# First feed-forward begun on half of its contraction, with the modulation as columns

### What does this kernel compute?

```python
sc = jax.nn.silu(c)
mod = (sc @ ada_w[l] + ada_b[l])[:, None, :]          # 9 rows of 1024
(sh1, sc1, g1, sh2, sc2, g2, sh3, sc3, g3) = jnp.split(mod, N_MOD, axis=-1)

y = rmsnorm(h, ffn1_pre_g[l]) * (1.0 + sc1) + sh1     # h is the input x
y = (silu(y @ w_gate) * (y @ w_up)) @ w_down           # 1024 -> 2816 -> 1024
h = h + 0.5 * g1 * rmsnorm(y, ffn1_post_g[l])
...                                                    # mixers, a second feed-forward, an expert layer
```

### Which lines change?

The order of the four modulation tiles becomes scale half, shift half, scale half, shift half. The input is normed and transposed without the modulation (`xT`); the modulation is summed straight into columns (one column per 128 outputs), so that scale and shift are per-partition scalars that ScalarE (`y_top`) and VectorE (`y_part`, `y_rest`) apply to `xT`. The weights of the first four feed-forward tiles are read in four chunks of their own, places outside the ring: chunks 0 and 1 hold contraction steps 0 to 3 of the four tiles, and are read between the fourth and fifth modulation chunk; chunks 2 and 3 hold steps 4 to 7, and are read behind the eighth. TensorE multiplies the first halves of the four tiles between the modulation matmuls of the second half, leaves the sums in the four banks, and adds the second halves when the second half of `y` is there. From the fifth tile on the kernel is as before. The gain row is read as one row of 4 KB and turned into columns, where it was read spread over 128 partitions. The core of the diff:

```diff
+        FIRST_TILES = 4
+        first_chunks = [
+            ((arena5, arena5_r, 2048), halves((arena2_r, 0), (arena2_r, 1024))),
+            ((arena5, arena5_r, 0), halves((arena2_r, 2048), (arena2_r, 3072))),
+            ((arena3, arena3_r, 1024), top_slots["ffn"][0]),
+            ((arena5, arena5_r, 2048), halves((arena2_r, 0), (arena2_r, 1024)))]
+        xT = arena3[:, 3072:5120].rearrange("p (k s) -> p k s", s=S)
+        y_part = arena4[:, 1024:2048].rearrange("p (k s) -> p k s", s=S)
...
-        FIRST_ROWS = [2, 3, 0, 1]
+        FIRST_ROWS = [2, 0, 3, 1]
...
+        def first_columns_pe(pe, tile, but):
+            bank = A.take(pe)
+            A.evacuated_but(pe, but)
             for j in range(4):
+                ins = pe.matmul(bank[:, j:j + 1], partial(tile)[:, j * P:(j + 1) * P], cst("ones")[:, 0:1], start=True, stop=True)
+            if tile == FIRST_ROWS[0]:
+                pe.wait_ge(sem("first_gain_in"), 16)
+                for j in range(KT):
+                    ins = pe.matmul(bank[:, 8 + j:9 + j], gain_row[:, j * P:(j + 1) * P], cst("ones")[:, 0:1], start=True, stop=True)
+            ins.then_inc(A.done, 1)
+        def first_turns_pe(pe):
+            for t in range(TT):
+                pe.wait_ge(sem("x_normed"), t + 1)
+                for k in range(0, KT, 4):
+                    bank = V.take(pe)
+                    for j in range(4):
+                        ins = pe.transpose(bank[:, j * P:(j + 1) * P], yb[:, t, (k + j) * P:(k + j + 1) * P], ident)
+                    ins.then_inc(V.done, 1)
+        def first_part_pe(pe, bank, i, part, js=range(2)):
+            c = i // 2 + 2 * part
+            _, rest, tops = first_chunk(c)
+            at = i % 2 * HALF
+            rest = rest[:, at:at + HALF].rearrange("p (k n) -> p k n", k=KT // 2)
+            top = tops[i % 2].rearrange("p (k n) -> p k n", k=KT // 2)
+            pe.wait_ge(sem("first_y_split"), 2 * part + 2)
+            pe.wait_ge(sem("first_weights_split"), 2 * c + i % 2 + 1)
+            for j in js:
+                cut = slice(j * P, (j + 1) * P)
+                for k in range(KT // 2):
+                    f = part * (KT // 2) + k
+                    _, last = three_passes(pe, bank[:, j * S:(j + 1) * S].rearrange("p (t s) -> p t s", t=TT),
+                                           (top[:, k, cut], rest[:, k, cut]),
+                                           (y_top[:, :, f, :], y_rest[:, :, f, :]), j == f == 0, j == 1 and f == KT - 1)
+            return last
...
-            sc_a, sc_b, sh_a, sh_b = FIRST_ROWS
+            sc_a, sh_a, sc_b, sh_b = FIRST_ROWS
             rows = A.take(pe)
             first_rows_pe(pe, rows, sc_a, 0)
             first_rows_pe(pe, rows, sc_a, 1)
             pe.wait_ge(sem("const_in"), 16)
-            for last, tile in ((sc_a, sc_b), (sc_b, sh_a)):
-                total, rows = A.take(pe), A.take(pe)
-                first_rows_pe(pe, rows, tile, 0)
-                A.evacuated_but(pe, 2)
-                first_sum_pe(pe, total, last)
-                first_rows_pe(pe, rows, tile, 1)
+            first_turns_pe(pe)
+            first_columns_pe(pe, sc_a, 1)
+            rows = A.take(pe)
+            first_rows_pe(pe, rows, sh_a, 0)
+            first_rows_pe(pe, rows, sh_a, 1)
+            first_columns_pe(pe, sh_a, 1)
+            V_seen["ffn1"] = V.filled.n
+            first_banks = [V.take(pe)]
+            first_part_pe(pe, first_banks[0], 0, 0)
+            rows = A.take(pe)
+            first_rows_pe(pe, rows, sc_b, 0)
+            first_banks.append(V.take(pe))
+            first_part_pe(pe, first_banks[1], 1, 0).then_inc(sem("first_parts"), 1)
+            first_rows_pe(pe, rows, sc_b, 1)
+            first_banks.append(V.take(pe))
+            first_part_pe(pe, first_banks[2], 2, 0, (0,))
+            first_columns_pe(pe, sc_b, 1)
             rows = A.take(pe)
             first_rows_pe(pe, rows, sh_b, 0)
-            A.evacuated_but(pe, 1)
-            first_sum_pe(pe, V.take(pe), sh_a, V)
-            for i in range(2):
-                first_turn_pe(pe, V.take(pe), i)
             first_rows_pe(pe, rows, sh_b, 1)
-            A.evacuated(pe)
-            first_sum_pe(pe, V.take(pe), sh_b, V)
-            for i in range(2, 4):
-                first_turn_pe(pe, V.take(pe), i)
+        def first_sums_act(act, place, with_gain=False):
+            bank = A.get(act)
+            if with_gain:
+                nc.scalar.copy(gain_cols, bank[:, 8:16])
+            return nc.scalar.activation(place, bank[:, 0:4], ACT.Copy, scale=1.0 / 32)
+        def first_tops_act(act, c, parts=range(2)):
+            whole, _, tops = first_chunk(c)
+            for i in parts:
+                act.wait_ge(sem(f"first_landed{c}{i}"), 16)
+                nc.scalar.copy(tops[i], whole[:, i * HALF:(i + 1) * HALF]).then_inc(sem("first_top_ready"), 1)
+        def first_y_act(act, part):
+            act.wait_ge(sem("scale_known"), part + 1)
+            act.wait_ge(sem("shift_known"), part + 1)
+            act.wait_ge(sem("x_turned"), 4)
+            for k in range(4 * part, 4 * part + 4):
+                nc.scalar.activation(y_top[:, :, k, :], xT[:, k, :].rearrange("p (t s) -> p t s", t=TT), ACT.Identity,
+                                     bias=shift_sums[:, k:k + 1], scale=scale_cols[:, k:k + 1]).then_inc(sem("y_top_ready"), 1)
...
+            sc_a, sh_a, sc_b, sh_b = FIRST_ROWS
+            ada_groups_act(act, sc_a)
+            first_sums_act(act, scale_sums[:, 0:4], True).then_inc(A.free, 1)
+            ada_groups_act(act, sh_a)
+            first_sums_act(act, shift_sums[:, 0:4]).then_inc(sem("shift_known"), 1)
+            act.wait_ge(sem("shift_known"), 1)
+            act.sem_inc(A.free, 1)
+            first_y_act(act, 0)
+            first_tops_act(act, 0)
+            first_tops_act(act, 1)
+            ada_groups_act(act, sc_b)
+            first_sums_act(act, scale_sums[:, 4:8]).then_inc(A.free, 1)
+            ada_groups_act(act, sh_b)
+            first_tops_act(act, 2, (0,))
+            first_sums_act(act, shift_sums[:, 4:8]).then_inc(sem("shift_known"), 1)
+            act.wait_ge(sem("shift_known"), 2)
+            act.sem_inc(A.free, 1)
+            first_y_act(act, 1)
+            first_tops_act(act, 2, (1,))
+            first_tops_act(act, 3)
+            split_stage("act", "ffn1")
...
+            dve.wait_ge(sem("x_in"), 16)
             for t in range(TT):
+                rstd = inverse_root_dve(t)
+                nc.vector.tensor_scalar(yb[:, t, :], xh[:, t, :], rstd, None, ALU.mult).then_inc(sem("x_normed"), 1)
+            for i in range(2 * TT):
+                t, k = i // 2, i % 2 * 4
                 bank = V.get(dve)
+                nc.vector.tensor_copy(xT[:, k:k + 4, t * P:(t + 1) * P], bank[:, :].rearrange("p (j s) -> p j s", j=4)
+                                      ).then_inc(sem("x_turned"), 1)
+            dve.wait_ge(sem("x_turned"), 4)
+            nc.vector.memset(small[:, 510:511], 0.0).then_inc(V.free, 4)
+            first_scale_dve(dve, 0)
+            first_y_dve(dve, 0)
+            first_y_rest_dve(dve, 0)
+            first_rests_dve(dve, 0)
+            first_rests_dve(dve, 1)
+            first_scale_dve(dve, 1)
+            first_y_dve(dve, 1)
+            first_rests_dve(dve, 2, (0,))
+            first_y_rest_dve(dve, 1)
+            first_rests_dve(dve, 2, (1,))
+            first_rests_dve(dve, 3)
+            turns.n = 8
+            split_stage("dve", "ffn1")
...
                 if tag == "ffn1":
-                    rest_of_tile_dve(dve, i + 1)
+                    if i + 1 >= FIRST_TILES:
+                        rest_of_tile_dve(dve, i + 1)
                     if i < FT - 1:
...
+            for c in range(2):
+                for i in range(2):
+                    sp.dma_start(first_half(c, i), first_source(c, i)).then_inc(sem(f"first_landed{c}{i}"), 16)
             for g in range(SLOTS, len(source)):
+                if g == split_at[FIRST_TILES]:
+                    for c in (2, 3):
+                        if c == 3:
+                            sp.wait_ge(sem("first_parts"), 1)
+                        for i in range(2):
+                            sp.dma_start(first_half(c, i), first_source(c, i)).then_inc(sem(f"first_landed{c}{i}"), 16)
                 if g == 29:
                     sp.dma_start(const[:, 2 * P:], dram["const"][:, 2 * P:]).then_inc(sem("masks_in"), 16)
                 sp.wait_ge(begun, g - 2)
                 sp.dma_start(ring[:, g % SLOTS, :], stream[source[g]]).then_inc(landed[g % SLOTS], 16)
                 if g in row_behind:
                     h = row_behind.index(g)
+                    if h == 0:
+                        sp.wait_ge(sem("first_parts"), 2)
                     if h >= 2:
                         sp.wait_ge(sem("row_step"), 4 * (h - 1))
                     if h >= EARLY_ROWS:
...
```

(100 more changed lines are left out.)

### Where does the old version spend its time?

One profiled execution on the slowest core, in us unless ns is written; L12 is line 12 of the kernel. 1 busy time (PEld: TensorE's weight loads), 2 busy tenths in 40 slices (PEclk: granted clock), 3 DMA queues, 4 the chain that ended last, 5 costly groups with the idle time before them and its releaser, 6 DMA issues.

```text
span 1725.6 us, 32733 instructions
## 1 busy us (share of the span) xinstructions
PE 1681.0 (97%) x12718; PEld 1498.1 (87%) x12718; DVE 1143.9 (66%) x1883; ACT 789.0 (46%) x1239; POOL 357.0 (21%) x325
## 2 busy tenths in 40 slices
PE   6999999999999999999899999999999999999997
PEld 2999869977999889878779999999999988888886
DVE  4877857687555556874663899488899644444445
ACT  4433445656444454642243544555444433333334
POOL 2000100111000100000010667500000155555553
PEclk9999999999999999999999999999999999999999
DMA  9878855427555544430045455555555566666665
GB/s 361 292 268 304 307 209 192 147 98 265 186 202 183 191 143 147 149 126 21 27 171 173 123 173 177 164 159 159 160 160 160 173 193 194 194 192 189 193 193 169
DMA packets 64960, 314.40 MB, mean 182 GB/s; under 512 B 7216, under 2 KB 7632, under 8 KB 45776
## 3 DMA queue, kind: packets, MB, share of 16 engines
q1 hardware_dynamic: 63504, 305.94, 53.8%
q10 hardware_dynamic: 1280, 6.82, 1.1%
q0 software_dynamic: 64, 0.04, 0.0%
HBM read 311.72 MB, written 1.05 MB: 181 GB/s over the span
## 4 chain that ended last, share of the span: by engine, by line
PE 90%; DVE 3%; DMA 3%; ACT 2%; POOL 1%; issue 1%; SPq 0%; DVEq 0%; ACTq 0%
PE bank L421 25%; PE bank L422 25%; PE bank L423 25%; DMA ring<-in_stream 2%; PE bank L2904 2%; DMA ring<-in_experts 1%; PE bank L2877 1%; PE bank L2463 1%; POOL ring_rounded L3210 1%; DVE ring_rounded L381 1%; PE bank L1446 1%; PE bank L2476 1%; PE bank L855 1%; PE bank L2116 1%; PE bank L2130 0%
## 5 line engine op out<-in xcount | busy, mean ns | idle before, releaser
L423 PE MATMUL bank<-yb_rounded,ring_rounded 128*128 128x256 f32 x2032 | 575.0, 283 | 0.0
L2995 ACT CAST ring_rounded<-ring 128x1024 fp32r<-128x1024 f32 x248 | 260.5, 1051 | 291.8 <-DMA ring<-in_experts 291.8
L423 PEld LDWEIGHTS bank<-yb_rounded,ring_rounded 128*128 128x128 f32 x2032 | 389.6, 192 | 0.0
L381 DVE TENSOR_TENSOR ring_rounded<-ring,arena_rounded 128x1024 fp32r<-128x1024 f32 x230 | 272.8, 1229 | 110.0 <-ACT arena_rounded L367 109.3
L421 PE MATMUL bank<-yb_rounded,arena_rounded 128*128 128x256 f32 x1104 | 315.6, 286 | 1.2 <-issue 0.9
L422 PE MATMUL bank<-yT_rounded,arena_rounded 128*128 128x256 f32 x1104 | 312.8, 283 | 0.0
L3170 DVE TENSOR_TENSOR ring_rounded<-ring,ring_rounded 128x1024 fp32r<-128x1024 f32 x128 | 157.2, 1228 | 191.8 <-ACT ring_rounded L2995 191.8
L421 PE MATMUL bank<-yb_rounded,ring_rounded 128*128 128x256 f32 x960 | 278.4, 290 | 1.6 <-POOL ring_rounded L3210 0.7
L422 PE MATMUL bank<-yT_rounded,ring_rounded 128*128 128x256 f32 x960 | 271.4, 283 | 0.0
L367 ACT CAST arena_rounded<-ring 128x1024 fp32r<-128x1024 f32 x230 | 229.1, 1048 | 89.9 <-PE bank L421 77.8
L422 PE MATMUL bank<-ring_rounded,arena_rounded 128*128 128x512 f32 x688 | 268.1, 390 | 0.0
(11 more groups left out here) (447 smaller groups left out, 2611.7 us busy)
## 6 DMA issues: line engine op xcount, KB each, us to landing
ring<-in_stream SPq DMA_DIRECT2D x140, 1024.0 KB, 4.9
ring<-in_experts SPq DMA_DIRECT2D x256, 512.0 KB, 3.6
field<-in_stream SPq DMA_DIRECT2D x28, 512.0 KB, 7.1
field<-in_stream SPq DMA_DIRECT2D x4, 1024.0 KB, 8.4
yT<-in_stream SPq DMA_DIRECT2D x4, 512.0 KB, 5.9
field<-in_gains ACTq DMA_DIRECT2D x3, 512.0 KB, 7.8
field<-in_gains ACTq DMA_DIRECT2D x1, 1536.0 KB, 6.5
const<-in_const SPq DMA_DIRECT2D x1, 1473.0 KB, 11.7
```

Source lines behind the costliest of these rows:

```text
L381: ins = nc.vector.tensor_tensor(ring_r[:, g % SLOTS, half], ring[:, g % SLOTS, half], top.bitcast(F32), ALU.subtract)
L423: return first, pe.matmul(bank, s_rest, m_top, start=False, stop=stop)
L2995: nc.scalar.copy(expert_top[:, n % E_SLOTS, :], expert_w[:, n % E_SLOTS, :]).then_inc(expert_top_ready, 1)
```

### How fast was the old version?

| | before |
|---|---|
| median of 3 runs | 1726.47 us |
| profiled execution, its own time | 1727.38 us |
| span of its profile | 1725.6 us |
| TensorE matmul busy | 1681.0 us (97%) |
| VectorE busy | 1143.9 us (66%) |
| ScalarE busy | 789.0 us (46%) |
| GpSimd busy | 357.0 us (21%) |
| TensorE's share of the chain that ended last | 90% |

### What was expected?

TensorE was taken to bound the kernel from the first feed-forward tile, the modulation stream before it. Second halves ending 3 to 5 us earlier, less about 3 us of waits, left about 1.5: 1725.0 us, 8 in 10 within 1720.5 to 1730.

### What happened to the run time?

The kernel needs nearly the same time, 0.46% more.

The changed kernel takes 1734.4 us (median of 6 runs, 1733.65 to 1734.85); the kernel before took 1726.35 us beside it. The ratio is 1.0046, with a 95% interval of 1.0036 to 1.0057: slower by 8 us.

The account below looks back on a forecast made before the run.

Parts of the forecast that it names:

- A tile costs 5.72 us, and TensorE bounds the kernel from the first tile on: Feed-forward tiles: TensorE-bound from the first; 5.97 us per tile with its share of the sum, about 5.72 without.
- The first half tile begins at 25 to 27 us: TensorE's first half tile: waits for four modulation chunks, sums, scaled input and a weight split, put at 25 to 27 us.
- From there TensorE is nearly busy, and the second half of `y` is there at 43 to 45 us: After the first half tile's start: half tiles (11.4 us), four chunks (1.06 us each), column sums; second halves end at 54 to 56.
- Two chunks more ahead of the last sum cost 5 us of stream: Before the last modulation sum: two more chunks read ahead at 2.48 us each, 5.0 us against the change.
- VectorE takes back about 3 us in front of the fifth and sixth tile: During the second halves: VectorE's splits, hidden tiles and row parts make TensorE wait about 3 us, leaving about 1.5 us gain.
- The strongest way to the other side: Serial VectorE and ScalarE steps before the first half tile, and row parts, outweigh the gain: 1730.5 us; slower by over 0.2%: 0.20.
- the 59.3 that the prediction reckoned for the kernel before: End of the first four tiles before the change: 76.47 us less three tiles, about 59.3 us.
- the 3 to 5 us forecast ahead of VectorE's part: At the second halves' end, 54 to 56 us: 3 to 5 us ahead of before, until VectorE takes back part.

### Why was the prediction wrong?

A small gain was forecast, 1725.0 us; the kernel took 1734.4, 8 us more than before. The main cause is that TensorE's order put the first half tile (four contraction steps of the first tile), which had to wait for the first half of `y`, ahead of modulation matmuls that were ready or nearly so. TensorE stood from 25.5 to 30.7 us, the granted clock fell to 0.50, and the second half of `y` came late. With the two chunks of the second scale half multiplied ahead of that half tile, an exchange of two steps and nothing else, the mark (the sum behind the 7th tile, from which on all these kernels run at one pace) came at 79.37 us where the change had put it at 85.17 (76.47 before), and the time fell from 1734.4 to 1730.2 us. Of these 5.80 us, 2.59 are the clock, since needless matmuls in the same gap won that much; the rest, 3.21, is the wait by difference.

- *A tile costs 5.72 us, and TensorE bounds the kernel from the first tile on.* Right: the sums four tiles apart stand 23.89 us apart before and after.
- *The first half tile begins at 25 to 27 us.* Too early: it began at 30.68 us. From the shift half's column sum it took 5.2 us: top of `y` 2.07, remainder 1.29, weight remainder about 1.2, and the steps between. The start was late as well, by 1.34 us.
- *From there TensorE is nearly busy, and the second half of `y` is there at 43 to 45 us.* This is the step that failed. The second halves began at 53.96 us, about 10 us later. Some 4.7 of these, by the middle of the ranges, were handed on: all the modulation of the second half stood behind the first half tile in TensorE's order, and so came late by as much as that did. The other 5.3 arose behind it, 23.3 us from the first half tile to the second halves where the prediction allowed 18. By TensorE's timeline the half tiles took 14.6 us for the 11.4 allowed (the first took 5.39 at a granted clock of 0.50; with the gap filled it took 3.04 at 1.00), the four modulation chunks 5.7 for 4.2, and 1.25 went into a wait for VectorE; the column sums took 0.7 less than the room left for them. The sum counted TensorE's work, put the wait in front of it too small and the clock at nothing. The Trainium skill, "TensorE: Matmul & The Clock Gate", section "HAM oscillation — how this bites in real kernels", describes groups of matmuls with a wait for data between them, of which each starts cold. The trace agrees: the granted clock was 0.57 in the wait, 0.50 in the group behind it, and 1.00 where needless matmuls filled the wait.
- *Two chunks more ahead of the last sum cost 5 us of stream.* Not borne out in this order: TensorE's waits after the change name the stream nowhere. The DMA engines stood idle from 30.6 to 38.5 us instead, since the next request waited for TensorE. With the two chunks ahead of the first half tile the wait for the stream was 0.7 us.
- *VectorE takes back about 3 us in front of the fifth and sixth tile.* Right in kind but too large: TensorE waits 1.27 us and 0.44 us there. With VectorE's row parts made 8 columns wide the second wait went and the first stayed. By the trace that one comes from ScalarE, which copies the fifth tile's weights only after the third tile's SiLU; no run moved those copies.
- *The strongest way to the other side: the serial steps before the first half tile and the row parts, the fifth tile 4 us late, 1730.5 us.* The first of its two grounds was the right one, but it was priced without the clock and without what stood behind: the fifth tile began at 67.02 us, about 7.7 us behind the 59.3 that the prediction reckoned for the kernel before. Of the row parts the run with narrow ones showed about 0.7 us.

Nothing that was tried made the change win. Before, TensorE's waits between 10 and 80 us were 5.0 us in all, 1.9 of them for the stream; filling those gaps could win no more than the 5.0, so the 3 to 5 us forecast ahead of VectorE's part would have needed nearly all of them. With the two chunks ahead of the first half tile there are still 5.3 us of waits for ScalarE and VectorE and 0.7 for the stream. The 2.9 us by which the mark is then still late were not taken apart by a run: the later start (1.35 us) and the longer waits (1.0 us) make 2.35 of them by the traces, which is argued, not shown. Putting the four first half tiles behind all the modulation won nothing either (1734.92 us): TensorE then stood 3.9 us waiting for ScalarE, which had four weight copies to do before the sum's copy, and the granted clock fell there (0.67 and 0.64 in the 5 us stretches around it).

### What carries over to other kernels?

Before work is moved into another engine's gaps, add up that engine's waits in the stretch: here it was 5.0 us, against 11.4 us of work moved. An instruction that waits at the head of an engine's order delays what stands behind it, so put in front of it whatever is ready, and above all the work that the next loads are waiting for. A gap on TensorE can cost more than its length: behind the wait of 5.2 us the granted clock was 0.50, behind one of 1.6 us it was 1.00. Price the work behind a gap at the clock that the profile shows for work behind such gaps.

### What was not expected of the hardware?

VectorE's small multiplies seem to have been held by GpSimd's memsets. The eight multiplies that spread silu(c) (128 x 32 each; min, median and longest in ns, first and last start in us) are in the kernel before:

```profile
L938 DVE TENSOR_SCALAR tiny<-tiny,cols x8: 222/2190/2631, 7.0 to 9.9; 128x32 f32<-128x32 f32 x8
```

In the kernel after:

```profile
L1054 DVE TENSOR_SCALAR tiny<-tiny,cols x8: 234/6125/6558, 4.4 to 5.4; 128x32 f32<-128x32 f32 x8
```

After the change with the gain row's memset put behind the long one:

```profile
L1054 DVE TENSOR_SCALAR tiny<-tiny,cols x8: 222/4812/5254, 4.4 to 9.9; 128x32 f32<-128x32 f32 x8
```

A multiply that takes 0.23 us alone took up to 6.56 us. GpSimd's memset of 6.09 us ended at 9.61 us before and at 11.36 us after the change, and the multiplies ended at 10.15 and 11.49 us; they began 2.6 us earlier after the change and ended later. With the small memset behind, the long ones last until 9.61 us again and the last end at 11.41 us, behind the small memset's end at 11.37. The Trainium skill, "SBUF — State Buffer", section "Who interferes with whom", says that a `tensor_scalar` in its two-port mode and a GpSimd instruction exclude each other for a whole instruction. The trace agrees with such a lock; no run took the memsets away altogether, and none shows in which mode these multiplies ran. It is the likely reason for TensorE's start 1.34 us later, since the gain row's memset and load were put in front of the long memset, but that is not shown: with the small memset behind the long one TensorE still began at 11.46 us.
